# Both ends of the expert stage: last tile scattered by TensorE, router by token, residual ahead of the last attention product

### What is the reference?

```python
def rms_norm(x, g):
    x32 = x.astype(F32)
    y = x32 * lax.rsqrt(jnp.mean(x32 * x32, axis=-1, keepdims=True) + EPS)
    return (y * g.astype(F32)).astype(x.dtype)
...
def moe_swiglu(h, w_router, w1, w3, w2):
    b, s, d = h.shape
    t = h.reshape(b * s, d)
    logits = (t @ w_router).astype(F32)
    top_v, top_i = lax.top_k(logits, TOP_K)
    top_w = jax.nn.softmax(top_v, axis=-1)
    gates = jnp.sum(jax.nn.one_hot(top_i, N_EXPERTS, dtype=F32) * top_w[..., None], axis=-2).astype(t.dtype)
    out = jnp.zeros_like(t)
    for e in range(N_EXPERTS):
        out = out + gates[:, e:e + 1] * swiglu(t, w1[e], w3[e], w2[e])
    return out.reshape(b, s, d)
...
        xp = xp + mp[2] * op
        xs = xs + ms[2] * os_
        hp = modulate(rms_norm(xp, norm2_g[i]), mp[3], mp[4])
        hs = modulate(rms_norm(xs, norm2_g[i]), ms[3], ms[4])
...
            fp = moe_swiglu(hp, moe_router[j], moe_w1[j], moe_w3[j], moe_w2[j])
            fs = moe_swiglu(hs, moe_router[j], moe_w1[j], moe_w3[j], moe_w2[j])
        xp = xp + mp[5] * fp
        xs = xs + ms[5] * fs
```

### What does the change do?

In the last attention pair the sum over the earlier pairs is multiplied by the gate and added to the stream before the last output product ends, and that product is gated and added by itself, block by block. In the norm ahead of the experts, eight banks of the accumulator are used in place of two, and ScalarE and VectorE share the modulation. The logits are made with the tokens on the partitions (eight numbers a row), which drops a copy and three transposes. VectorE takes one of three copies of the turned tokens, and the exponent of the gates is no longer waited for ahead of the selection. In the first expert pass, the next tile's rows are turned and split two chunks earlier. A tile's result is stored during the next tile. The last tile isn't stored: a selection matrix for its rows and the weight of each row are made ahead of the expert stage; its result is scaled, split in two parts, and spread over the tokens by twelve matmuls, while the gather from the table waits for the tile before it alone. The last down product waits for its hidden values by group.

```diff
...
-            norm_act(act, "moe", 1, 1, "mla_x", 0)
-            act.wait_ge(sem("tok_turned"), 1)
-            for c in range(TC):
-                act.activation(xn[:, c, :].rearrange("p (k b a) -> p b a k", k=DK, b=DK),
-                               ps[:, 2 * c:2 * c + 2, :].rearrange("p u (b a k) -> p (u b) a k", b=DK // 2, k=DK), ACT.Copy)\
-                    .then_inc(sem("tok_made"), 1)
+            norm_act(act, "moe", 1, 1, "mla_x", 0, MOE_BANKS, blocks=range(0, DK, 2))
+            def token_views(c):
+                return (xn[:, c, :].rearrange("p (k b a) -> p b a k", k=DK, b=DK),
+                        ps[:, 2 * c:2 * c + 2, :].rearrange("p u (b a k) -> p (u b) a k", b=DK // 2, k=DK))
+            for c in (0, 2):
+                act.wait_ge(sem("tok_turned"), c + 1)
+                act.activation(*token_views(c), ACT.Copy).then_inc(sem("tok_made"), 1)
             act.wait_ge(sem("gap_made"), 1)
...
                 make_hi(act, MOE + k + 3)
+                if k == 2:
+                    act.wait_ge(sem("last_tile"), TC + 1)
+                    act.activation(selT[:, :], ps[:, 6, 0:T], ACT.Copy).then_inc(sem("last_tile"), 1)
                 if k == UP:
                     silu(MOE + UP, None)
-                if k == 11:
+                if k == 2 * UP - 3:
                     rows_hi(xgh[:, :, :], (sem("xg_turned"), 1))
-            def y_out(e, s, static, signal):
-                L = None if static else (e, TILE_CH)
-                act.wait_ge(chunk_used, at(s, L))
-                if not static:
-                    act.wait_ge(sem("y_stored"), at(0, (e, 16)))
-                act.activation(ybuf[:, :], ps[:, 6:8, :].rearrange("p a b -> p (a b)"), ACT.Copy).then_inc(sem("y_copied"), 1)
-                act.wait_ge(sem("y_copied"), at(2, None if static else (e, 1)))
-                act.dma_start(ys_dram[0:P, :] if static else ys_dram[ds(e * P, P), :], ybuf[:, :]).then_inc(signal, 16)
+            def store_y(src_rows, count, signal):
+                act.wait_ge(sem("y_copied"), count)
+                act.dma_start(src_rows, ybuf[:, :]).then_inc(signal, 16)
...
                         hidden_hi(k - 1, L3)
+                    if k == 1 and not static:
+                        store_y(ys_dram[ds(e * P - P, P), :], at(1, L1), sem("y_stored"))
                     if k == UP:
...
                         rows_hi(xgh[:, :, :], (sem("xg_turned"), at(2, L1)))
-                y_out(e, NEXT + TILE_CH, static, sem("y_stored"))
+                act.wait_ge(chunk_used, at(NEXT + TILE_CH, L))
+                if not static:
+                    act.wait_ge(sem("y_stored"), at(0, (e, 16)))
+                act.activation(ybuf[:, :], ps[:, 6:8, :].rearrange("p a b -> p (a b)"), ACT.Copy).then_inc(sem("y_copied"), 1)
...
                 hidden_hi(g, (last, 3))
+            store_y(ys_dram[ds(last * P - P, P), :], at(1, (last, 1)), sem("y_last"))
             for k in range(3):
                 make_hi(act, NEXT + k + 3, (last, TILE_CH))
-            y_out(last, NEXT + 2 * NG, False, sem("y_last"))
+            act.wait_ge(sem("y_split"), 1)
+            act.activation(yh[:, :], ybuf[:, :], ACT.Copy).then_inc(sem("y_split"), 1)
...
                                               ALU.mult).then_inc(sem("p_made"), 1)
+                def gated(c):
+                    return gate[:, 1 if c == 0 else 0, :]
+                def earlier(c, part):
+                    if part == 0:
+                        step(dve.tensor_tensor(yacc[:, c, :], yacc[:, c, :], gated(c), ALU.mult))
+                    else:
+                        step(dve.tensor_tensor(x[:, c, :], x[:, c, :], yacc[:, c, :], ALU.add))
                 if more:
...
                     keys(n + 1, L)
+                else:
+                    dve.wait_ge(sem("att_y"), TC * n + 1)
+                    dve.wait_ge(sem("gate_in"), 96)
+                    earlier(0, 0)
                 for h in range(2):
...
                     dve.tensor_copy(pT[:, h, 512:7 * P], ps[:, 5 + 2 * h, 0:T]).then_inc(sem("pT_lo"), 1)
-                make_lo(dve, out_chunk + 1 if more else MOE + 1, L(3))
+                if more:
+                    make_lo(dve, out_chunk + 1, L(3))
+                else:
+                    earlier(1, 0)
+                    earlier(1, 1)
                 for h in range(2):
...
                     query_rotation(n + 1, L)
-                add_out(0)
-                if more:
+                    add_out(0)
                     query_scale(n + 1, L)
-                add_out(1)
-                if more:
+                    add_out(1)
                     make_lo(dve, out_chunk + 2, L(3))
-                add_out(2)
+                    add_out(2)
+                else:
+                    earlier(0, 1)
+                    earlier(2, 0)
+                    earlier(2, 1)
+                    for c in range(TC):
+                        if c < 2:
+                            dve.wait_ge(sem("out_made"), 2 * n + c + 1)
+                        else:
+                            dve.wait_ge(chunk_used, MOE)
+                        dve.tensor_tensor(yacc[:, c, :], ps[:, 2 * c:2 * c + 2, :].rearrange("p a b -> p (a b)"), gated(c),
+                                          ALU.mult).then_inc(sem("att_y"), 1)
+                        dve.wait_ge(sem("att_y"), TC * n + c + 2)
+                        dve.tensor_tensor(x[:, c, :], x[:, c, :], yacc[:, c, :], ALU.add).then_inc(sem("mla_x"), 1)
...
             attend(NPAIR - 1, more=False)
-            dve.wait_ge(sem("att_y"), TC * NPAIR + 1)
-            dve.wait_ge(sem("gate_in"), 96)
-            residual(dve, step, "mla", lambda c: yacc[:, c, :])
+            dve.wait_ge(sem("mla_x"), TC)
             norm_dve(dve, step, "moe")
+            dve.wait_ge(sem("mods"), 16)
+            for j in range(1, DK, 2):
+                dve.wait_ge(*of_norm("moe", "turned", DK, j + 1))
+                for cond, a, b in ((1, 0, P), (0, P, T)):
+                    dve.tensor_scalar(hf[:, j, a:b], ps[:, MOE_BANKS[j], a:b], modA[:, 1, 1, cond, j:j + 1],
+                                      modv[:, 1, cond, 2, j:j + 1], ALU.mult, ALU.add).then_inc(sem("moe_modulated_odd"), 1)
+            make_lo(dve, MOE + 1)
             dve.wait_ge(sem("moe_const"), 6)
-            dve.wait_ge(sem("logit_rows"), 1)
-            dve.tensor_copy(lgT[:, :], ps[0:NE, 5, 0:T]).then_inc(sem("logit_copied"), 1)
-            dve.wait_ge(sem("logits_made"), 1)
             L, W, O1, O2, L2, GT, M, TMP = (rt[:, i, :, :] for i in range(8))
...
-            step(dve.tensor_copy(L, ps[:, 6, 0:TC * NE].rearrange("p (c e) -> p c e", c=TC)))
             for c in range(TC):
                 step(dve.tensor_scalar(rev[:, c, :], iota[:, 0:NE], -1.0, float(NE), ALU.mult, ALU.add))
+            dve.wait_ge(sem("logits_made"), 1)
+            dve.tensor_copy(L, ps[:, 5:8, 0:NE]).then_inc(sem("logits_read"), 1)
+            dve.wait_ge(sem("logits_read"), 1)
...
             dve.tensor_tensor(gap[:, :, 0:1], stt[:, :, 2:3], stt[:, :, 0:1], ALU.subtract).then_inc(sem("gap_made"), 1)
-            dve.wait_ge(sem("gap_exp"), 1)
-            step(dve.tensor_scalar(gap[:, :, 2:3], gap[:, :, 1:2], 1.0, None, ALU.add))
-            step(dve.reciprocal(gap[:, :, 3:4], gap[:, :, 2:3]))
+            dve.wait_ge(sem("tok_turned"), 2)
+            dve.tensor_copy(xn[:, 1, :].rearrange("p (k b a) -> p b a k", k=DK, b=DK),
+                            ps[:, 2:4, :].rearrange("p u (b a k) -> p (u b) a k", b=DK // 2, k=DK)).then_inc(sem("tok_made"), 1)
             dve.wait_ge(sem("ranked"), 1)
...
             dve.tensor_copy(rows_of[:, :, :], rowf[:, :, :]).then_inc(sem("rows_made"), 1)
+            dve.wait_ge(sem("gap_exp"), 1)
+            step(dve.tensor_scalar(gap[:, :, 2:3], gap[:, :, 1:2], 1.0, None, ALU.add))
+            step(dve.reciprocal(gap[:, :, 3:4], gap[:, :, 2:3]))
...
             dve.tensor_copy(tab[0:1, 0:NX + 2], ids[0:1, 0:NX + 2]).then_inc(sem("tab_ready"), 1)
-            dve.sem_inc(sem("y_copied"), 1)
+            first = jt[:, 6, 0:1]
+            step(dve.tensor_scalar(first, cum[:, NE - 1:NE], float(NE - 1), float(P), ALU.add, ALU.mult))
+            step(dve.tensor_scalar(off[:, :, :], rowf[:, :, :], first, None, ALU.subtract))
+            step(dve.scalar_tensor_tensor(out=GL[:, :, 0:1], in0=off[:, :, 0:1], scalar=0.0, in1=gap[:, :, 3:4],
+                                          op0=ALU.is_ge, op1=ALU.mult))
+            step(dve.tensor_tensor(gap[:, :, 4:5], gap[:, :, 1:2], gap[:, :, 3:4], ALU.mult))
+            step(dve.scalar_tensor_tensor(out=GL[:, :, 1:2], in0=off[:, :, 1:2], scalar=0.0, in1=gap[:, :, 4:5],
+                                          op0=ALU.is_ge, op1=ALU.mult))
+            step(dve.tensor_tensor(GL[:, :, 0:1], GL[:, :, 0:1], GL[:, :, 1:2], ALU.add))
+            step(dve.memset(GL[:, :, 1:2], 0.0))
+            step(dve.memset(GL[:, 0:1, 1:2], 1.0))
+            for c in range(TC):
```

(98 more changed lines are left out.)

### What did one profiled run look like?

The page is one execution under the profiler, slowest core; times in us unless marked ns, Lnnn a source line. Parts: engine busy times, 40 slices in busy tenths (PEclk is TensorE's granted clock), DMA queues, the critical chain, the costliest instruction groups (busy, mean ns, idle before and its releaser), DMA issues.

```text
span 1518.0 us, 18585 instructions
## 1 busy us (share of the span) xinstructions
PE 1380.8 (91%) x6639; PEld 1107.7 (73%) x6639; DVE 1054.2 (69%) x1351; ACT 750.3 (49%) x753; POOL 60.3 (4%) x97
## 2 busy tenths in 40 slices
PE   4999959999999979799999948899999999999983
PEld 1885436899999967687777735688787878878762
DVE  1586995433333366788888753878888888888864
ACT  2420253231313144556555524667777777777751
POOL 2000000400000001000000011000000000000001
PEclk8999989999999989799999977999999999999996
DMA  9888265994343323221222312989999999999963
GB/s 357 297 335 320 79 241 209 371 363 138 111 138 111 104 68 109 74 80 63 76 76 83 111 57 99 351 298 373 356 396 372 368 366 395 374 355 395 373 231 139
DMA packets 91161, 349.54 MB, mean 230 GB/s; under 512 B 6911, under 2 KB 43079, under 8 KB 61927
## 3 DMA queue, kind: packets, MB, share of 16 engines
q1 hardware_dynamic: 80672, 315.38, 56.2%
q0 software_dynamic: 8144, 26.52, 4.8%
q10 hardware_dynamic: 2295, 6.98, 1.2%
HBM read 324.01 MB, written 24.84 MB: 230 GB/s over the span
## 4 chain that ended last, share of the span: by engine, by line
PE 77%; DVE 12%; ACT 5%; issue 3%; DMA 1%; DVEq 0%; ACTq 0%; POOL 0%; POOLq 0%
PE ps L267 22%; PE ps L269 22%; PE ps L268 22%; DVE v L937 3%; DVE wl L251 2%; PE ps L1666 2%; ACT wh L245 2%; DVE hm L1321 2%; PE ps L1392 2%; PE ps L1697 1%; PE ps L1438 1%; PE ps L1670 1%; PE ps L326 1%; PE ps L1806 1%; DVE x L353 1%
## 5 line engine op out<-in xcount | busy, mean ns | idle before, releaser
L251 DVE TENSOR_TENSOR wl<-raw,wh 128x2048 fp32r<-128x2048 f32 x253 | 575.8, 2289 | 162.1 <-ACT wh L245 161.9
L245 ACT ACTIVATE wh<-raw 128x2048 fp32r<-128x2048 f32 x253 | 484.8, 1917 | 327.8 <-PE ps L269 274.7
L267 PE MATMUL ps<-wh,xgh 128*128 128x512 f32 x432 | 174.6, 404 | 5.5 <-DVE xgl L1311 5.5
L268 PE MATMUL ps<-wl,xgh 128*128 128x512 f32 x432 | 171.9, 398 | 0.0
L269 PE MATMUL ps<-wh,xgl 128*128 128x512 f32 x432 | 171.8, 398 | 0.0
L267 PE MATMUL ps<-hTh,wh 128*128 128x384 f32 x480 | 164.7, 343 | 0.0
L268 PE MATMUL ps<-hTl,wh 128*128 128x384 f32 x480 | 163.3, 340 | 0.0
L269 PE MATMUL ps<-hTh,wl 128*128 128x384 f32 x480 | 163.2, 340 | 0.0
L267 PE MATMUL ps<-wh,hgh 128*128 128x512 f32 x288 | 117.2, 407 | 10.4 <-DVE hgl L1327 6.4
L268 PE MATMUL ps<-wl,hgh 128*128 128x512 f32 x288 | 114.9, 399 | 0.0
L269 PE MATMUL ps<-wh,hgl 128*128 128x512 f32 x288 | 114.8, 399 | 0.0
(11 more groups left out here) (280 smaller groups left out, 2080.1 us busy)
## 6 DMA issues: line engine op xcount, KB each, us to landing
raw<-in_moe_w SPq DMA_DIRECT2D x180, 1024.0 KB, 6.0
raw<-in_ada_w SPq DMA_DIRECT2D x48, 1024.0 KB, 6.4
raw<-in_ffn_w SPq DMA_DIRECT2D x33, 1024.0 KB, 6.4
raw<-in_conv_pw SPq DMA_DIRECT2D x12, 1024.0 KB, 10.9
raw<-in_mla_wo SPq DMA_DIRECT2D x8, 1024.0 KB, 4.8
xs_dram<-hf POOLq DMA_DIRECT2D x14, 512.0 KB, 18.1
ys_dram<-hf POOLq DMA_DIRECT2D x14, 512.0 KB, 19.4
raw<-in_mla_wuq SPq DMA_DIRECT2D x8, 768.0 KB, 4.7
```

What stands on the lines that cost most here:

```text
L245: act.activation(wh[:, split_no(s) % HL, :], raw[:, s % RAW, :], ACT.Copy).then_inc(hi_made, 1)
L251: eng.tensor_tensor(wl[:, split_no(s) % HL, :], raw[:, s % RAW, :], wh[:, split_no(s) % HL, :], ALU.subtract).then_inc(lo_made, 1)
L267: nc.tensor.matmul(out_, sh, mh, start=start, stop=False)
L268: nc.tensor.matmul(out_, sh, ml, start=False, stop=False)
```

### What were the times without the change?

| what | value |
| --- | --- |
| median of 3 runs | 1517.55 us (1517.14 to 1518.44) |
| profiled execution: its time, its span | 1519.81 us, 1518.0 us |
| busy over the span: TensorE, VectorE, ScalarE, GpSimd | 1380.8, 1054.2, 750.3, 60.3 us |
| last attention product ends, first expert product starts | 895.18 us, 942.91 us |
| 895.20 to 909.00 us (residual and norm): granted TensorE clock | 0.68 |
| 909.00 to 916.50 us (transposes and modulation): clock | 0.50 |
| 916.50 to 925.40 us (logits, transposes of tokens): clock | 0.96 |
| 942.90 to 1012.00 us: TensorE busy, clock, share of the DMA engines | 63.04 of 69.10 us, 0.95, 0.84 |
| 1090.00 to 1455.00 us: the same | 364.24 of 365.00 us, 1.00, 0.97 |
| last split of hidden values (three) | 1470.30 to 1472.20 us |
| last down product starts, ends | 1472.41 us, 1491.68 us |
| last addition ends, span ends | 1514.93 us, 1518.0 us |

### What happened to the run time?

The kernel now needs 1.6% less time.

The changed kernel takes 1493.14 us (median of 4 runs, 1492.56 to 1495.25) against 1517.99 us of the kernel before, a ratio of 0.9835 with a 95% interval of 0.9816 to 0.9853: 24.9 us less. The span of its profiled execution is 1490.8 us, that of the kernel before 1518.0 us.

| from, to | before, us | after, us | difference |
| --- | --- | --- | --- |
| start, end of the last attention product | 895.18 | 892.95 | -2.2 |
| ..., first transpose of the norm | 13.82 | 7.84 | -6.0 |
| ..., first matmul of the gather | 23.43 | 19.84 | -3.6 |
| ..., first expert product | 10.48 | 9.74 | -0.7 |
| ..., first matmul of the last down product | 529.50 | 523.66 | -5.8 |

A forecast was written before the change was run, and what follows sets the result against it. The prediction took single-step chains to bound the time after attention and after the last product, with TensorE setting the pace between; 6.1 + 2.2 + 3 + 2 + 8.3 = 21.6 us less gave 1496 us, range 1490 to 1504.

The forecast's parts named there:

- Residual ahead of the product: Behind the last attention product: the old sum's share is done during the last pair, leaving two operations; about 6.1 us less.
- Norm and router: Ahead of the selection: norming and modulation get shorter, but logits take 48 passes with weight loads in place of 16; no gain.
- Selection: Ahead of the gather: selection no longer waits for all token copies and the exponent behind them; about 2.2 us less.
- Gather: Ahead of the expert stage: VectorE's new selection of the last tile, some 16 small steps, fits beside the gather; no gain counted.
- First expert pass: TensorE's 5.5 us idle for the next tile's rows goes, but the hidden product waits behind a chunk's split; 3 us gain.
- Last down product: Last tile: its product starts after the first of three hidden splits; 2 us less.
- Tail: After the last product: store and gather go, VectorE runs 3.6 us past the end; 18 us from 26.3, about 8.3 less.
- slower tiles by the moved stores: Expert stage: stores among the hidden copies delay each of ten tiles by over 2 us; 1521 us; chance of slower overall 0.03.
- transfers that take back an earlier start: Expert stage: transfers at 0.97 could take back some of an earlier start; no size or chance of its own given.

### Why was the forecast right, and where a step missed?

The main cause: work that nothing overlapped left the ends of the expert stage, while the stage itself, where TensorE is busy for 364 of 365 us, kept its pace and passed an earlier start on to the end (5.9 of 6.1 us where the residual alone was moved in the old kernel). The measured time is 1493.1 us against a forecast of 1496 us (1490 to 1504), 24.9 us of gain against 21.6. What came on top are terms that the forecast took as nothing (norm and router 2.5 us, gather 0.7) or too small, less 1.1 us at the selection.

- **Residual ahead of the product: forecast 6.1 us, in the traces 6.0.** VectorE's steps behind the last attention product fall from 8.56 to 2.48 us. In the old kernel alone, this part brought 5.9 us. Undone in the changed kernel it cost 13.0 us: there TensorE had the low clock from the norm's first transpose until just ahead of the gather, the way between them took 3.4 us longer, and the expert stage began at 0.72. The first twelve transposes found the low clock in both kernels (2.79 us), and only in the changed one it rose behind them, so the length of the pause alone doesn't explain the excess. Filling the pause with idle matmuls took back about half of that excess by the traces (6.7 to 3.2 us; ratio to the old kernel 0.9896 in place of 0.992, with overlapping intervals); what decides the rest is open.
- **Norm and router taken together as no gain: missed, 2.5 us.** From the first transpose to VectorE's copy of the logits the time fell from 15.34 to 12.88 us. The forecast let the 48 weight loads eat what eight banks and two modulating engines save. With the old router put back into the new norm it took 13.33 us, and the gather came no later (19.22 against 19.84 us): the gain came with the new norm, as with the early residual alone and the old norm it still took 14.95 us. Eight banks, two engines, and a clock of 0.97 behind the first twelve transposes, where the old norm had 0.50 in all 24, weren't tried apart. The router by token is worth nothing that these runs can measure (1494.6 us without it against 1493.1, intervals overlapping).
- **Selection: forecast 2.2 us, measured 1.1.** The mis-sized term is the token transposes: 5.20 us in place of 3.06, since the clock had fallen under the router's passes of 8 columns and was 0.53. With the old router's 384 columns the clock stayed at 0.97 to 1.00, the transposes took 3.06 us, and this stretch gave its 2.2 us.
- **Gather: not in the sum, 0.7 us.** The stretch from the gather's first matmul to the first expert product fell from 10.48 to 9.74 us, at a mean clock of 0.82 in place of 0.75. VectorE's selection of the last tile fits beside it as forecast, but only just: the next step waited 0.2 us for it.
- **First expert pass: forecast 3 us, measured 3.6 up to the end of the last full tile.** The wait of 5.5 us became one of 2.5 us at the first hidden transposes, for the reason named in the forecast (the hidden product stands behind a chunk's split). With the old order and the old wait ahead of the last down product put back, the kernel took 7.1 us more, 5.1 of them between the first expert product and the last down product (3.9 by the order, 1.2 by the wait).
- **Last down product: forecast 2 us from the wait for the first of three hidden splits, measured 2.3, of which this wait is 1.2.** TensorE idles 4.1 us ahead of the product in place of 6.4; with the wait for all three splits put back it idled 5.3. The other 1.1 us weren't in the forecast's reason, and that the size came out is luck: the store of the tile ahead no longer stands before ScalarE's first hidden split, which starts 2.9 us behind the start of the hidden transposes in place of 5.1 (the store's place wasn't tried apart). The product itself took 0.6 us less (19.27 to 18.66), which isn't put down to the change: over all profiles the same 72 matmuls took 18.6 to 19.6 us.
- **Tail: forecast 18 us, measured 18.1 (26.3 before).** VectorE is late by 3.8 us, forecast 3.6. With the old tail put back the kernel took 8.5 us more: 11.3 us pass there from the copy of the last result to the first combination, for a store and the first two gathers.
- **The two risks that were named, slower tiles by the moved stores and transfers that take back an earlier start, did not come.** The forecast priced the first at 1521 us, which takes 2.5 us for each of ten tiles. From 1077.5 to 1442.5 us TensorE is busy for 364.30 of 365.00 us at a DMA share of 0.97, with each tile's store now in the next tile, as it was for 364.24 us in the kernel before.

### What carries over to other kernels?

Where one engine is full in the long stage, look at its ends: here the steps that stood alone counted in full, and what was done on old data ahead of the last product cost nothing that shows (5.9 of 6.1 us came back). A result that goes through memory only to be gathered can be spread by a few matmuls with a selection matrix made earlier. Undoing parts one at a time (residual 13.0, tail 8.5, rows and wait 7.1, router 1.5 us, 30.1 in all against 24.9) does not give shares of the gain when a part also moves the clock.

### What did the runs show of the hardware?

TensorE's granted clock fell to its low level (1.2 GHz, shown as 0.5) while the engine was busy for the whole stretch: in the changed kernel it was 0.53 from 907.76 to 918.62 us, behind passes of 8 columns and in transposes, after 1.00 just before. With the old router's passes of 384 columns at the same place it stayed at 0.97. The fall cost 2.1 us in the 24 token transposes alone (5.20 us in place of 3.06). The Trainium skill, page "TensorE: Matmul & The Clock Gate", section "What's actually happening", says that the throttled state is the default and that activity releases it. The trace agrees for pauses: idle behind the last attention product, the engine's clock was 0.50 from 899.00 us to its first transpose at 900.79. For activity the runs agree only in part: with the residual put back behind the product, the engine was busy from 911.28 to 929.00 us, in transposes and passes of 8 columns, and its clock stayed at 0.50.
